# Feed-forward input stages: the split of the next weights moved ahead of the wait for the accumulator

**Profiler page.** The page is one execution under the profiler, slowest core; times in us unless marked ns, Lnnn a source line. Parts: engine busy times, 40 slices in busy tenths (PEclk is TensorE's granted clock), DMA queues, the critical chain, the costliest instruction groups (busy, mean ns, idle before and its releaser), DMA issues.

```text
span 2129.8 us, 34007 instructions
## 1 busy us (share of the span) xinstructions
PE 2014.9 (95%) x13036; PEld 1773.7 (83%) x13036; DVE 1517.0 (71%) x2771; ACT 880.6 (41%) x1386; POOL 365.7 (17%) x354
## 2 busy tenths in 40 slices
PE   6899999978999999988999999999998998999998
PEld 6789999857999888755888878888887865999998
DVE  6569987586998659876787668575567956675554
ACT  4634444254445432376243332212214336554443
POOL 0003324002234600001100222202240000004223
PEclk9999999979999999899999999999998999999999
DMA  6345565604556522101444325454554210554552
GB/s 231 139 161 204 193 250 192 218 1 153 184 196 219 187 89 90 59 1 42 178 177 171 116 79 200 156 196 168 208 197 149 99 60 4 195 178 159 196 188 91
DMA packets 46991, 318.14 MB, mean 149 GB/s; under 512 B 5008, under 2 KB 8080, under 8 KB 9488
## 3 DMA queue, kind: packets, MB, share of 16 engines
q1 hardware_dynamic: 45568, 309.58, 40.2%
q0 software_dynamic: 1296, 6.82, 0.9%
HBM read 315.33 MB, written 1.05 MB: 149 GB/s over the span
## 4 chain that ended last, share of the span: by engine, by line
PE 85%; DVE 9%; ACT 4%; issue 1%; DMA 0%; POOL 0%; DVEq 0%; ACTq 0%; POOLq 0%
PE ps L661 82%; ACT arena L1153 3%; PE ps L906 2%; DVE w_lo L1548 2%; DVE small L1749 1%; DVE arena L1769 1%; DVE arena L1922 1%; DVE ps L1738 1%; DVE arena L1655 1%; ACT L1153 1%; DVE arena L1525 0%; ACT w_hi L1153 0%; DMA x<-x_in 0%; PE ps L1069 0%; DVE arena L1802 0%
## 5 line engine op out<-in xcount | busy, mean ns | idle before, releaser
L661 PE MATMUL ps<-h_hi,w_hi 128*128 128x256 f32 (+1 forms) x2616 | 834.9, 319 | 31.1 <-DVE h_lo L1535 12.4
L661 PE MATMUL ps<-h_lo,w_hi 128*128 128x256 f32 (+1 forms) x2616 | 825.1, 315 | 0.0
L661 PE MATMUL ps<-h_hi,w_lo 128*128 128x256 f32 (+1 forms) x2616 | 824.9, 315 | 0.0
L1548 DVE TENSOR_TENSOR w_lo<-ring,w_hi 128x1024 fp32r<-128x1024 f32 x457 | 584.7, 1286 | 327.1 <-ACT w_hi L1153 326.6
L1153 ACT ACTIVATE w_hi<-ring 128x1024 fp32r<-128x1024 f32 x457 | 479.0, 1056 | 564.2 <-PE ps L661 516.0
L661 PEld LDWEIGHTS ps<-h_hi,w_hi 128*128 128x128 f32 x2616 | 498.5, 191 | 71.3 <-issue 20.3
L661 PEld LDWEIGHTS ps<-h_lo,w_hi 128*128 128x128 f32 x2616 | 499.1, 191 | 33.2
L661 PEld LDWEIGHTS ps<-h_hi,w_lo 128*128 128x128 f32 x2616 | 498.1, 190 | 33.0
L1153 ACT ACTIVATE arena<-ps 128x512 f32<-128x512 f32 (+2 forms) x246 | 140.7, 574 | 374.3 <-PE ps L661 325.5
L1569 DVE SCALAR_TENSOR_TENSOR ps<-ring,arena 128x512 f32<-128x512 f32 x320 | 223.6, 766 | 0.0
L661 PE MATMUL ps<-hid_hi,w_hi 128*128 128x256 f32 (+1 forms) x736 | 223.2, 303 | 0.0
(11 more groups left out here) (193 smaller groups left out, 2044.5 us busy)
## 6 DMA issues: line engine op xcount, KB each, us to landing
ring<-wstream SPq DMA_DIRECT2D x290, 1024.0 KB, 4.8
arena<-c_in POOLq DMA_DIRECT2D x7, 512.0 KB, 4.4
arena<-rpb POOLq DMA_DIRECT2D x2, 1536.0 KB, 6.5
x<-x_in SPq DMA_DIRECT2D x2, 1024.0 KB, 12.2
out<-arena SPq DMA_DIRECT2D x8, 128.0 KB, 2.1
cst<-consts SPq DMA_DIRECT2D x1, 928.0 KB, 12.0
prm<-params SPq DMA_DIRECT2D x1, 580.0 KB, 10.6
ring<-wstream SPq DMA_DIRECT2D x1, 512.0 KB, 3.5
```

What stands on the lines that cost most here:

```text
L661: ins = nc.tensor.matmul(*a, **k)
L1548: V.tensor_tensor(w_lo[:, job % SPLITS, :], raw_job(job), w_hi[:, job % SPLITS, :].bitcast(F32), ALU.subtract).then_inc(weights_ready, 1)
```

**Timings so far.**

- Median of 3 runs: 2132.24 us (2131.65 to 2136.11)
- Profiled execution, its own time: 2131.65 us
- Span of the profile: 2129.8 us
- TensorE (PE) busy: 2014.9 us, 95%
- VectorE (DVE) busy: 1517.0 us, 71%
- ScalarE (ACT) busy: 880.6 us, 41%
- GpSimd (POOL) busy: 365.7 us, 17%
- Mean granted TensorE clock: 0.969 of full speed
- The first operation of the change (line 1700) runs: from 150.3 to 655.3 us

**Task.**

```python
D_MODEL = 1024; SEQ = 256; D_FF = 3072; FFN_CONV = 3

def rmsnorm(x, g):
    xf = x.astype(jnp.float32)
    y = xf * lax.rsqrt(jnp.mean(xf * xf, axis=-1, keepdims=True) + EPS)
    return (y * g.astype(jnp.float32)).astype(x.dtype)

def conv_ffn(x, w_in, conv_w, conv_b, w_out):
    a, b = jnp.split(x @ w_in, 2, axis=-1)
    a = causal_dwconv(a, conv_w, conv_b)
    return (jax.nn.gelu(a) * b) @ w_out

    for layer in range(DEPTH):
...
        h = h + conv_ffn(rmsnorm(h, ffn_norm_g[layer]), ffn_w_in[layer], ffn_conv_w[layer],
                         ffn_conv_b[layer], ffn_w_out[layer])
```

**Modification.** For each of the four banks of a unit, the call of `ahead`, in which VectorE splits the job three places ahead, moves from between the multiply by the inverse root and the next operation to a place ahead of the wait for the bank (in the first unit of a stage, ahead of the wait for the root and of its reciprocal too). The multiply is now followed directly by the wait for its end. The number of operations, their sizes and the order of the splits among themselves stay. ScalarE, TensorE, GpSimd and the transfers have the same program.

```diff
@@ -1691,15 +1691,14 @@
                     for e in range(2):
+                        ahead(st, 4 * j + e, i)
                         if isinstance(n, int) and n + e == 0:
                             dve.wait_ge(root_ready, roots.next())
                             V.reciprocal(rs[:, 0:S], rs[:, 0:S]).then_inc(root_inverted, 1)
                             dve.wait_ge(root_inverted, l + 1)
                         full(st, e, n)
                         o, a = f_conv[:, e, :], acc[e][:, 0:S]
-                        V.tensor_tensor(a, a, rs[:, 0:S], ALU.mult).then_inc(dve_step, 1)
-                        ahead(st, 4 * j + e, i)
-                        dve.wait_ge(dve_step, step.next())
+                        link(V.tensor_tensor(a, a, rs[:, 0:S], ALU.mult))
                         w = [column("ffn_cw", n, 2 * CONV_F, (l * KF1 + e) * CONV_F + d) for d in range(CONV_F)]
                         link(V.tensor_scalar(o, a, w[CONV_F - 1], column("ffn_cb", n, 2, l * KF1 + e), ALU.mult, ALU.add))
                         for d in range(1, CONV_F):
@@ -1710,10 +1709,9 @@
                             else:
                                 ins.then_inc(acc_free[e], 1)
                     for e in range(2):
+                        ahead(st, 4 * j + 2 + e, i)
                         full(st, 2 + e, n)
-                        V.tensor_tensor(acc[2 + e][:, 0:S], acc[2 + e][:, 0:S], rs[:, 0:S], ALU.mult).then_inc(dve_step, 1)
-                        ahead(st, 4 * j + 2 + e, i)
-                        dve.wait_ge(dve_step, step.next())
+                        link(V.tensor_tensor(acc[2 + e][:, 0:S], acc[2 + e][:, 0:S], rs[:, 0:S], ALU.mult))
                         dve.wait_ge(act_tile_ready, at.next())
                         product(f"ffn{l}", n, e, f_prod[:, e, :], f_gelu[:, e, :], acc[2 + e][:, 0:S])
```

**Effect.**

| | before | changed |
|---|---|---|
| Median | 2132.24 us (2130.48 to 2136.11, 5 runs) | 2146.89 us (2134.29 to 2150.36, 5 runs) |
| Profiled execution, its own time | 2131.65 us | 2143.21 us |
| Span of the profile | 2129.8 us | 2141.3 us |
| DVE busy | 1517.0 us | 1521.3 us |

What follows compares the result with a forecast made beforehand. TensorE was taken to bound the two feed-forward input stages, with VectorE becoming the bound after the change: 6 to 11 us lost, 2.6 us gained at the starts, likeliest plus 6 us, so 2138 us, range 2130 to 2145.

Steps and rivals of the forecast that it cites:

- That VectorE would pass TensorE: In the feed-forward input stages VectorE becomes the bound by 0.25 to 0.5 us per unit, 6 to 11 us over 22 units.
- The price of one uncovered wait: In each unit, a multiply followed directly by its reader takes 0.57 us instead of 0.34: 0.23 us more, four times.
- The room: On VectorE, 0.4 to 0.65 us free in each unit of TensorE's 10.88 us, set against 0.9 us extra.
- The start gain: At each stage's start the fourth job's split (1.13 us) leaves the chain behind the reciprocal: TensorE gains about 1.3 us.
- The sum: Over the whole kernel: plus 3.5 to 8.5 us, likeliest plus 6; slower by over 0.2% given 0.58.

**Why the forecast had the direction and not the size.**

**The main cause of the outcome.** The changed kernel took 2146.89 us against 2132.24 us, ratio 1.0064, because the split of the next weights had filled the time between a multiply and the operation that reads its result, and now nothing does. From the start of a multiply to the next start VectorE took 0.34 us before and, in the loop, 0.62 to 0.70 us after. Over the 48 multiplies of a stage that is 16.1 us against 29.6 us in the first and 16.0 us against 30.4 us in the second. VectorE had little room: it became the bound, 11.41 us a unit against TensorE's 10.88 us. The waits for TensorE that it had to spare were 5.3 us in the two stages together. With the split put behind the bank's wait but still ahead of the multiply, the ratio stayed at 1.0062 (interval 1.0037 to 1.0087); with two multiplies a unit left out it fell to 0.9966 (0.9935 to 0.9997); with VectorE's loop written out, which shrinks the gaps to 0.04 us, to 0.9974 (0.9946 to 1.0001).

**That VectorE would pass TensorE: right.** In the profile before, VectorE was busy for 18.11 of 20 us where TensorE bounds. After, TensorE waits for splits in these stages and VectorE never for TensorE.

**The price of one uncovered wait, 0.23 us: too low, 0.28 to 0.36 us.** The forecast read a 0.15 us gap from a pair of convolution operations in the loop and put it behind the multiply. Measured behind the multiply were gaps of 0.28, 0.19, 0.21 and 0.21 us in a unit, so 1.24 us a unit instead of 0.92 us. In the loop the parameter columns and the values waited for are computed by register operations ahead of the reader; they had been under the split and came out with the gap. With the loop written out the same pair is 0.46 us apart, so most of the gap comes with the loop.

**The room, 0.4 to 0.65 us in every unit: the step that failed.** The forecast set the extra cost of each of 22 units against time that VectorE was to have free in each of them. In the kernel before it had such time only late in a stage. TensorE's matmuls of the first stage begin at 138.66 us, VectorE's first multiply, which needs the norm's root, at 150.31 us. VectorE works this lag off at about 10.4 us a unit against TensorE's 10.88 us, and it waits for TensorE only after it has caught up, from 201.68 us on in the first stage and from 608.17 us on in the second. The first multiply of the third to sixth unit, and of the ninth:

```profile
169.96 0.42 DVE L1700 TENSOR_TENSOR ps<-ps,rs 128x256 f32<-128x256 f32 x1
...
180.36 0.42 DVE L1700 TENSOR_TENSOR ps<-ps,rs 128x256 f32<-128x256 f32 x1
...
190.79 0.43 DVE L1700 TENSOR_TENSOR ps<-ps,rs 128x256 f32<-128x256 f32 x1
...
201.68 0.43 DVE L1700 TENSOR_TENSOR ps<-ps,rs 128x256 f32<-128x256 f32 x1 [0.52 <-PE ps L661]
...
234.31 0.43 DVE L1700 TENSOR_TENSOR ps<-ps,rs 128x256 f32<-128x256 f32 x1 [0.25 <-PE ps L661]
```

From the eighth unit on the waits alternate between 0.65 and 0.25 us, so the unit that was read ended in one of the longer ones. All of them ahead of that multiply, in both stages, come to 5.3 us in 11 waits:

```profile
PE ps L661: 5.3, 11
```

That was the whole room, 0.24 us for each of 22 units. With it, the forecast's own price and its own start gain give 24 units x 0.92 us, less 5.3 us, less 2.6 us, that is 14.2 us, where it said 6 us. One unit of the steady part was taken for all.

**What was given back and not forecast.** The splits became shorter: 2.7 us in the first stage and 4.0 us in the second, beside the first split of 1.2 us that left the chain (59.2 to 55.3 us and 58.9 to 53.7 us). The long ones go with GpSimd, which splits a product meanwhile. In the kernel before 40 of the 96 splits of the two stages took 1.26 to 1.73 us, and GpSimd was at work during all 40; the other 56 took 1.21 or 1.22 us, and 48 of those ran beside ScalarE's rounding for 0.7 us or more, with GpSimd idle. One of each kind:

```profile
189.05 1.41 DVE L1548 TENSOR_TENSOR w_lo<-ring,w_hi 128x1024 fp32r<-128x1024 f32 x1
189.55 1.51 POOL L552 TENSOR_TENSOR hid_lo<-arena,hid_hi 128x256 f32 x1 [0.16 <-POOL hid_hi L550]
...
197.63 1.21 DVE L1548 TENSOR_TENSOR w_lo<-ring,w_hi 128x1024 fp32r<-128x1024 f32 x1
197.74 1.05 ACT L1153 ACTIVATE w_hi<-ring 128x1024 fp32r<-128x1024 f32 x1
```

In the changed kernel 12 of the 94 splits behind the reciprocals took more than 1.25 us, again all 12 with GpSimd at work. No run took GpSimd's work away, so that it is the cause isn't shown. So the two stages together: 27.9 us of uncovered waits, less 5.2 us of waits and products, less 9.1 us of splits, is 13.6 us; the stages grew by 12.9 us, as the convolutions took 0.4 us more and the stretch behind the last product 0.9 us less (terms rounded).

**The start gain, 1.3 us a stage: nearly right.** With only the first split moved ahead of the root, the stages lasted 1.00 and 0.98 us less; the time's ratio was 0.9987, with an interval that holds 1 (0.9958 to 1.0016).

**The sum.** Forecast 6 us (3.5 to 8.5), measured 14.65 us between medians, 11.5 us between the profiled executions. The room is what made the forecast less than half of that. The other two errors nearly cancel, which is luck: the uncovered waits cost 27.9 us where 24 times 0.92 us are 22.1 us, and the shorter splits, which the forecast didn't have, gave 6.7 us back. The range also left out how far executions of one kernel lie apart: 31 of the kernel before went from 2126.77 to 2151.35 us.

**The two halves of the change, and what stays open.** With the change on banks 0 and 1 alone the ratio was 1.0039 (1.0023 to 1.0055), on banks 2 and 3 alone 1.0031 (1.0012 to 1.0050). The same room explains that each half costs time, though the second one's unit, 10.84 us, is shorter than TensorE's 10.88 us. From the reciprocal to the last product of a stage the kernel before takes 128.65 and 129.09 us, its waits for TensorE included; VectorE's time without such waits was 130.85 and 132.18 us with the one half and 129.27 and 131.15 us with the other. That is 5.3 and 2.7 us more in the two stages, at the lower ends of the intervals (4.9 to 11.7 us and 2.6 to 10.7 us). In the profile of the second half TensorE ran at the slower of its two paces, which the last section shows. Whether the change makes the slower pace more frequent, or the executions only fell so, isn't settled.

**What to carry to other kernels.**

Independent work between an operation and its reader isn't in the way: on an engine that is nearly full it is what makes the wait free, so before moving it, price each wait that comes to light, by a pair that has the same register work ahead of the reader. Take an engine's room from its waits for other engines summed over the whole stage, not from one unit and not from its idle share: an engine that starts a stage behind has no room until it has caught up. Where gaps come with a loop, writing the loop out can get them back, as it did here.

**What the runs showed of the hardware.**

**A dependent pair on VectorE.** Two neighbours without a dependence overlap: the split starts 0.34 us after the start of a multiply that lasts 0.43 us. With the wait for the multiply's end in between the reader starts after 0.46 us in written-out code, and after 0.62 to 0.70 us in a loop. The Trainium skill, "VectorE: DVE Perf Modes", section "The DRAIN you can't avoid", says of a chain of copies that "the semaphore costs nothing extra here"; here it costs 0.12 us a pair written out and 0.28 to 0.36 us in the loop, and the measurement decides. The Trainium skill, "Perfetto Trace Analysis", section "Per-engine timelines", says that the sequencer can decode the next instruction once one has been pushed to the wait queue, so ahead of the engine; that agrees with the kernel before, where the convolution follows a split of 1.22 us without a gap although it has the same register operations ahead of it.

**TensorE has two paces at full granted clock.** Weight loads in 20 us of the same stages (columns: stretch, then busy time and count of weight loads, granted clock, DMA share, GB/s), the kernel before and the one with banks 2 and 3 changed:

```profile
225.00:245.00 20.00, 20.00 (x179) 1.00 0.55 179
```

```profile
225.00:245.00 20.00, 20.00 (x172) 1.00 0.49 179
```

Both never stall and both have the granted clock at 1.00, 2.4 GHz, but one starts a 128x256 matmul every 0.113 us and the other every 0.117 us (929 and 894 in the 105 us from 165 us on). Over the 60 us from 200 us on, the durations shown for the same matmul and weight load (minimum, median, maximum in ns) were, before:

```profile
L661 PE MATMUL ps<-h_hi,w_lo x177: 275/276/277, 200.0 to 259.8; 128*128 128x256 f32 x177
L661 PEld LDWEIGHTS ps<-h_hi,w_lo x177: 187/188/188, 199.9 to 259.7; 128*128 128x128 f32 x177
```

and with banks 2 and 3 changed:

```profile
L661 PE MATMUL ps<-h_hi,w_lo x171: 281/281/281, 199.8 to 259.8; 128*128 128x256 f32 x171
L661 PEld LDWEIGHTS ps<-h_hi,w_lo x170: 192/192/192, 200.0 to 259.7; 128*128 128x128 f32 x170
```

The pace belongs to a stretch, not to a kernel: the written-out kernel ran its first stage at the fast one and its second at the slow one (TensorE busy throughout, 179 and 173 matmuls in 20 us; columns: busy us and count of PE, PEld, DVE, ACT, POOL, then granted clock, DMA share, GB/s):

```profile
225.00:245.00 20.00, 20.00 (x179) 20.00 (x178) 19.36 (x32) 9.13 (x12) 7.47 (x8) 1.00 0.55 206
620.00:640.00 20.00, 20.00 (x173) 20.00 (x172) 18.06 (x29) 9.11 (x11) 6.76 (x8) 1.00 0.55 202
```

That stage took 138.37 us instead of 133.24 us. The two executions compared in the table of the result both ran these stages at the fast pace (276 ns for this matmul in the changed kernel too), so the pace has no part in the 11.5 us between them. It may be a part of why executions of one kernel lie 10 to 20 us apart: the two profiles with slow feed-forward input stages, of the written-out kernel and of banks 2 and 3 changed, are each of the slowest of ten executions. With one profile a kernel this isn't shown, and what sets the pace no run here shows.
